# Sample attention with its score and value products spread over groups of 32 output rows

## The diff under test

The three long score products go to rows 0, 32 and 64 of their banks, and the loop over the two key halves g is outside, so that products next to each other write different rows. The value products of the selected and of the window branch are each split into two partial sums, in rows 0 to 15 and 32 to 47, with key tiles alternating between them; the product of the compressed branch moves between the selected tiles and the new key. VectorE reads the scores from their new rows, in two additions instead of one for the selected keys, and adds the two partial sums while it copies the result out: two copies, then two additions.

```diff
-    dve_smp.per = 15
+    dve_smp.per = 16
...
-                for a in range(2):
-                    for g in range(2):
-                        nc.tensor.matmul(psum[0:NH, a, :], qcur[:, g, :], kselt[:, g, a, :], start=(g == 0), stop=(g == 1))
+                keys = (lambda g: kselt[:, g, 0, :], lambda g: kselt[:, g, 1, :],
+                        lambda g: kwint[:, g].rearrange("p a n -> p (a n)"))
                 for g in range(2):
-                    nc.tensor.matmul(psum[0:NH, 2, :], qcur[:, g, :], kwint[:, g].rearrange("p a n -> p (a n)"),
-                                     start=(g == 0), stop=(g == 1))
+                    for a in range(3):
+                        nc.tensor.matmul(psum[32 * a:32 * a + NH, a, :], qcur[:, g, :], keys[a](g),
+                                         start=(g == 0), stop=(g == 1))
...
-                def out(r):
-                    return psum[0:NH, 2, r * 256:(r + 1) * 256] if r < 2 else psum[0:NH, 0, 0:256]
+                def out(r, e):
+                    return psum[32 * e:32 * e + NH, 2, r * 256:(r + 1) * 256] if r < 2 else psum[32 * e:32 * e + NH, 0, 0:256]
 
                 pe.sem_inc(carrier, 1)
-                nc.tensor.matmul(out(0), pcT[0:NCS, NH:2 * NH], vcmp[0:NCS, :], start=True, stop=True)
                 for n in range(8):
-                    nc.tensor.matmul(out(1), ptb[:, n * NH:(n + 1) * NH], pages_s[j][:, n % 4, n // 4, 256:512],
-                                     start=(n == 0), stop=False)
-                nc.tensor.matmul(out(1), ptn[:, 0:NH], vnew[j][:, 0:256], start=False, stop=True)
+                    nc.tensor.matmul(out(1, n % 2), ptb[:, n * NH:(n + 1) * NH], pages_s[j][:, n % 4, n // 4, 256:512],
+                                     start=(n < 2), stop=(n == 6))
+                nc.tensor.matmul(out(0, 0), pcT[0:NCS, NH:2 * NH], vcmp[0:NCS, :], start=True, stop=True)
+                nc.tensor.matmul(out(1, 1), ptn[:, 0:NH], vnew[j][:, 0:256], start=False, stop=True)
                 for n in range(4):
-                    nc.tensor.matmul(out(2), ptb[:, (8 + n) * NH:(9 + n) * NH], wins[j][:, n % 2, n // 2, 256:512],
-                                     start=(n == 0), stop=False)
-                mm = nc.tensor.matmul(out(2), ptn[:, NH:2 * NH], vnew[j][:, 256:512], start=False, stop=True)
+                    nc.tensor.matmul(out(2, n % 2), ptb[:, (8 + n) * NH:(9 + n) * NH], wins[j][:, n % 2, n // 2, 256:512],
+                                     start=(n < 2), stop=(n == 3))
+                mm = nc.tensor.matmul(out(2, 0), ptn[:, NH:2 * NH], vnew[j][:, 256:512], start=False, stop=True)
...
-                nc.vector.tensor_tensor(row[:, S_WIN:S_NEWW], psum[0:NH, 2, :], bias[:, S_WIN:S_NEWW], ALU.add)
-                s.link(nc.vector.tensor_tensor(row[:, S_SEL:S_NEWS].rearrange("p (a n) -> p a n", a=2), psum[0:NH, 0:2, :],
-                                               bias[:, S_SEL:S_NEWS].rearrange("p (a n) -> p a n", a=2), ALU.add), score_used)
+                nc.vector.tensor_tensor(row[:, S_WIN:S_NEWW], psum[64:64 + NH, 2, :], bias[:, S_WIN:S_NEWW], ALU.add)
+                nc.vector.tensor_tensor(row[:, S_SEL:S_SEL + NPAIR], psum[0:NH, 0, :], bias[:, S_SEL:S_SEL + NPAIR], ALU.add)
+                s.link(nc.vector.tensor_tensor(row[:, S_SEL + NPAIR:S_NEWS], psum[32:32 + NH, 1, :],
+                                               bias[:, S_SEL + NPAIR:S_NEWS], ALU.add), score_used)
...
                 nc.vector.tensor_copy(o_head[0:NH, 0:512], psum[0:NH, 2, :])
-                s.link(nc.vector.tensor_copy(o_head[0:NH, 512:768], psum[0:NH, 0, 0:256]), os_out)
+                s.link(nc.vector.tensor_copy(o_head[0:NH, 512:768], psum[32:32 + NH, 0, 0:256]))
+                nc.vector.tensor_tensor(o_head[0:NH, 256:512], o_head[0:NH, 256:512], psum[32:32 + NH, 2, 256:512], ALU.add)
+                s.link(nc.vector.tensor_tensor(o_head[0:NH, 512:768], o_head[0:NH, 512:768], psum[0:NH, 0, 0:256], ALU.add),
+                       os_out)
```

## The computation

```python
q  = q * NSA_HEAD_DIM ** -0.5
p_c = softmax(q @ kc.T + bias)            # 63 compressed blocks
o_c = p_c @ vc
imp = p_c @ overlap                       # picks 16 of 17 blocks of 64 keys
s_s = q @ k_selected.T + bias             # 1024 past keys and the new one, dropped block masked
o_s = softmax(s_s) @ v_selected
s_w = q @ k_window.T + bias               # 512 past keys and the new one
o_w = softmax(s_w) @ v_window
```

## Baseline

| | before |
|---|---|
| time, median of 3 runs | 1789.3 us (1787.27 to 1794.01) |
| time of the profiled execution | 1787.77 us |
| its span | 1786.2 us |
| TensorE matmul busy | 1575.8 us, 88% of the span |
| TensorE weight load busy | 1202.2 us, 67% |
| VectorE busy | 705.0 us, 39% |
| ScalarE busy | 526.8 us, 29% |
| granted TensorE clock, mean | 0.919 |

### Profiler output for the unedited kernel

One profiled execution on the slowest core, in us unless ns is written; L12 is line 12 of the kernel. 1 busy time (PEld: TensorE's weight loads), 2 busy tenths in 40 slices (PEclk: granted clock), 3 DMA queues, 4 the chain that ended last, 5 costly groups with the idle time before them and its releaser, 6 DMA issues. The chain is left out here.

```text
span 1786.2 us, 22923 instructions
## 1 busy us (share of the span) xinstructions
PE 1575.8 (88%) x8057; PEld 1202.2 (67%) x8057; DVE 705.0 (39%) x1800; ACT 526.8 (29%) x945; POOL 107.9 (6%) x147
## 2 busy tenths in 40 slices
PE   6989999999997998989999999995766888888687
PEld 3878787878875886878767767763534555555276
DVE  2056765675576001001541551461743333333212
ACT  4134334423441101012342332342432333333102
POOL 0011112111211000000000001001000000000000
PEclk7999999999998996999999999996878999999888
DMA  6075435444361340233043034004007444442111
GB/s 178 3 213 164 143 101 164 149 123 139 124 208 30 116 120 1 72 77 101 1 107 93 3 62 116 23 4 138 1 11 204 120 119 119 119 119 72 50 56 48
DMA packets 141544, 170.20 MB, mean 95 GB/s; under 512 B 46532, under 2 KB 108348, under 8 KB 141132
## 3 DMA queue, kind: packets, MB, share of 16 engines
q1 hardware_dynamic: 130120, 129.38, 25.6%
q0 software_dynamic: 11344, 39.79, 8.2%
HBM read 149.20 MB, written 24.32 MB: 97 GB/s over the span
## 5 line engine op out<-in xcount | busy, mean ns | idle before, releaser
L274 PE MATMUL psum<-arena 128*128 128x260 f32 x1536 | 356.8, 390 | 8.0 <-DMA arena<-in_ssd_w_in 8.0
L1481 PE MATMUL psum<-arena 128*128 128x260 f32 x1408 | 332.9, 394 | 7.7 <-DMA arena<-in_nsa_w_in 5.3
L274 PEld LDWEIGHTS psum<-arena 128*128 128x128 f32 x1536 | 291.8, 192 | 61.7 <-DMA arena<-in_ssd_w_in 8.4
L1481 PEld LDWEIGHTS psum<-arena 128*128 128x128 f32 x1408 | 268.0, 193 | 64.6 <-issue 13.1
L327 PE MATMUL psum<-arena 128*128 128x128 f32 (+9 forms) x1371 | 197.9, 288 | 91.8 <-DVE arena L1768 24.0
L327 PEld LDWEIGHTS psum<-arena 128*128 128x128 f32 (+9 forms) x1371 | 153.7, 147 | 144.0 <-issue 55.1
L1051 PE MATMUL psum<-arena 128*128 128x260 f32 x656 | 148.0, 389 | 6.7 <-PEq L595 4.8
L1051 PEld LDWEIGHTS psum<-arena 128*128 128x128 f32 x656 | 126.9, 194 | 27.1 <-issue 7.1
L1186 PE MATMUL psum<-arena 128*128 128x252 f32 x512 | 127.9, 413 | 5.4 <-ACT arena L1181 5.4
L1186 PEld LDWEIGHTS psum<-arena 128*128 128x128 f32 x512 | 106.5, 211 | 23.6 <-issue 4.8
L1693 ACT ACTIVATE arena<-arena 128x128 f32<-128x128 f32 (+3 forms) x128 | 71.9, 562 | 134.5 <-DVE arena L1785 129.3
(11 more groups left out here) (260 smaller groups left out, 1663.3 us busy)
## 6 DMA issues: line engine op xcount, KB each, us to landing
arena<-in_cache_kv SPq DMA_DIRECT2D x128, 256.0 KB, 4.2
arena<-in_ssd_w_in SPq DMA_DIRECT2D x16, 1024.0 KB, 5.7
arena<-in_nsa_w_in SPq DMA_DIRECT2D x16, 1024.0 KB, 5.3
arena<-scr_rows POOLq DMA_DIRECT2D x16, 520.0 KB, 6.7
arena<-in_ssd_w_in SPq DMA_DIRECT2D x16, 512.0 KB
arena<-scr_rows POOLq DMA_DIRECT2D x8, 1024.0 KB, 6.5
arena<-in_state_ssm POOLq DMA_DIRECT2D x16, 512.0 KB, 7.1
out_ssm_sample<-arena POOLq DMA_DIRECT2D x16, 512.0 KB, 7.0
```

What stands on the lines that cost most here:

```text
L274: mm = nc.tensor.matmul(psum[:, b + h, 0:HALF], w[:, k, n % 2 * P:(n % 2 + 1) * P], xn[:, k, h * HALF:(h + 1) * HALF], start=(k == 0), sto ...
L1481: mm = nc.tensor.matmul(psum[:, pair + h, 0:HALF], w[:, k, at * P:(at + 1) * P], xn[:, k, h * HALF:(h + 1) * HALF], start=(k == 0), stop=( ...
```

## Measured

New time over old: 0.9741, so faster.

| | before | after |
|---|---|---|
| time, median | 1789.24 us (4 runs) | 1740.95 us (1735.07 to 1753.72, 4 runs) |
| ratio to before | | 0.9741, 95% interval 0.9714 to 0.9768 |
| time of the profiled execution | 1787.77 us | 1753.72 us |

A forecast was written before the change was run, and what follows sets the result against it. TensorE was taken to bound the sample loop. Savings of 2.1 us (scores) and 3.1 us (values), less 0.3 and 0.1 us of VectorE work, gave -4.8 us a turn, -38 us in eight: 1752 us, range 1738 to 1768.

The forecast's parts named there:

- the sum of the turn: Sample loop: savings on scores and values less the added VectorE work, -4.8 us a turn, -38 us in eight turns.
- TensorE sets the pace in the sample loop: Sample loop: VectorE and ScalarE wait for TensorE behind value products (6.67 us) and scores (5.15 us); its savings move the turn.
- Two groups overlap nearly fully: Prompt's value products, alternating between two halves: 16 passes take 2.38 us, against 4.27 us one behind the other.
- The scores need 7 pass times: Six long score products: 7 pass times instead of 12 if only neighbours overlap, 3.0 us, saving 2.1 us a turn.
- The values need about 16 pass times: Fifteen value products, strictly alternating: about 16 pass times instead of 30, 3.5 us, saving 3.1 us a turn.
- 0.3 us for the two additions behind the values, 0.1 us for the split score addition: VectorE work added per turn: score banks come free later, 0.3 us on the path; split score addition some 0.1 more.
- The rival, a clock that falls over another 7 us: Each turn: shorter bursts lower the granted clock, costing 56 us, about 1807 us; slower by over 0.5% given 0.04.

## Looking back

### Why the prediction was right

The main cause of the measured outcome: products whose outputs lie in different groups of 32 rows run at the same time on TensorE. With all of them put back at row 0, and the new order and the added VectorE work kept, the scores went back from 1.72 to 5.15 us a turn, the values from 3.78 to 6.77 us, and the kernel from 1740.95 to 1782.94 us. That is 42 of the 48.3 us won. The rest is the clock that this kernel was granted: at the same mean granted clock it is 3.3 us longer than the kernel before the change (an estimate from the times and clocks of 13 executions of the latter), so the whole gain goes with the rows. The change also reordered the products. That order brings nothing by itself: in that run both kinds of product took as long as before the change, or 0.1 us longer.

The prediction was 1752 us with a range of 1738 to 1768; measured were 1740.95 us. The way was right and the overlap was priced too low; the median lies 3 us inside the range, and one of the four executions, 1735.07 us, below it. Of the 11 us between, 6.5 us are the sum of the turn (-38 us forecast, -44.5 us by the starts), and about 4 us are a granted clock that was a little higher in these executions, which was not forecast. Point by point:

- **TensorE sets the pace in the sample loop, so that what it saves moves the whole turn.** Right. The stretches that changed save 5.56 us a turn by the starts of TensorE's work, 44.5 us in eight turns; at the same granted clock the kernel is 44.6 us shorter (48.3 us by the medians). In the two profiled executions the loop shrank by 39 us, at a granted clock of 0.89 after against 0.91 before.
- **Two groups overlap nearly fully.** Right, and it could be read from the prompt's value products of the kernel before, which already alternated between two halves. The Trainium skill, TensorEngine Tiling (Array Packing), Key Properties, says that the tiles of the array operate independently, weight loads and matmuls both; this trace agrees, with three score passes inside 0.43 us where there was one.
- **The scores need 7 pass times (of 0.43 us) instead of 12, if only neighbouring passes overlap; 2.1 us saved.** This is the term that was mis-sized. They need 4 pass times, 1.72 us, and save 3.43 us. Three passes start at once, and all 12 take the time of the four that each of the three groups has. With the scores put back in the old program order, both products of one group first and then the next group, they still took 1.71 us: the overlap does not depend on which product stands next to which. The values were not tried in their old order. In eight turns the missing 1.3 us are 10.6 us, more than the 6.5 us by which the sum of -38 us fell short of -44.5 us; the terms below took the rest back.
- **The values need about 16 pass times (of 0.21 us for 256 columns), 3.5 us.** Close: 3.78 us. The product of the compressed branch, with 63 input rows among products with 128, ran alone for 0.53 us. With its rows filled up to 128 it ran beside its neighbours, and the values took 3.54 us. The same section of the Trainium skill says that a change of the tiling mode drains the engine; a product of 63 rows among those of 128 behaves like that here, but that 63 rows are another mode is not shown by these runs.
- **0.3 us for the two additions behind the values, 0.1 us for the split score addition.** Measured were 0.40 and 0.36 us. The added instructions themselves cost less than that: with all products at row 0 and the same VectorE instructions the two stretches grew by 0.20 and 0.07 us. What the sum left out is that a VectorE instruction starts 0.08 to 0.10 us later when it reads another group of rows than the one ahead of it: the three score additions start 0.70 us apart when they read rows 64, 0 and 32, and 0.60 us apart when all read row 0. The scores now wait 1.33 us for VectorE, where they waited up to 0.92 us for ScalarE; and the next pair of cache pages, which VectorE reorders behind its score additions, comes later, so TensorE's wait for it grew from 1.72 to 2.08 us. This gave back 0.76 of the 6.32 us that the products save in a turn.
- **The rival, a clock that falls over another 7 us in every turn and costs 56 us.** It did not come. The granted clock in the loop was 0.89 after against 0.91 before, in one execution each. The forecast took the clock of a turn to be 0.79 for ten microseconds and 1.00 elsewhere; in the 8 us ahead of those ten (1449 to 1457 us) it was 0.83. The clock does move totals: with all products at row 0 the kernel came out 6 us below the one before, although its turns hold more work, at a median granted clock of 0.927 against 0.919. What raised the clock there is open; no run isolated it.

With the scores alone spread the kernel took 1764.81 us, half of the gain; spreading the values as well brings the other half. What the values would bring alone was not measured.

### What to carry to other kernels

Where a matmul has at most 32 output rows, put independent products, or partial sums of one product, into different groups of 32 output rows; their passes then take the time of the longest group, here 4 pass times for the 12 of the scores, which did not have to be interleaved in the program. Keep the number of input rows the same, since a product with 63 rows among those with 128 ran alone. Count what the other engine has to add for the partial sums, and that it reads one group of rows after another: both come back as waits where the outputs are given free, here 0.76 us of 6.32 us, of which 0.27 us are the added instructions and 0.49 us the changing rows.

### What the runs showed of the hardware

- With the score products spread over the rows but in the old program order, the other groups' first passes started within 0.05 us of the first group's first, although all four passes of the first group, of 0.43 us each, stood ahead of it in the program.
- One product of 63 rows took 0.53 us by itself among products that went two by two, a pass pair in 0.22 us; filled up to 128 rows it started 0.02 us ahead of its neighbour.
- The same VectorE instruction starts 0.08 to 0.10 us later behind one that reads another group of 32 rows: three additions of 16x512 start 0.70 us apart when they read rows 64, 0 and 32, and 0.60 us apart when all read row 0. Two in a row that both read rows 32 to 47 start 0.45 us apart, against 0.44 us with both at row 0.
- The fastest and the slowest run after the change differ by 18.7 us (1735.07 and 1753.72 us), with mean granted clocks of 0.927 and 0.913.
